# Hybrid decoder block with a PEER layer: the token tiles in groups of 1, 1, 2, 2, 2 instead of 2, 2, 2, 2

### Which function is being tuned?

```python
proj = hn @ w_in                       # 1024 x 5888
att = sliding_window_attention(q_a, k_a, v_a, att_sinks)
ret = chunkwise_retention(q_r, k_r, v_r)
merged = sigmoid(gate_a) * (att @ w_att_branch) + sigmoid(gate_r) * (ret @ w_ret_branch)
h = x + merged @ w_out
# PEER, on rms_norm(h): 8 heads, 128 x 128 product keys, top 16
q = (hf @ w_query).reshape(T, 8, 2, 128)
s1, s2 = einsum(q[:, :, 0], sub_keys_1), einsum(q[:, :, 1], sub_keys_2)
v1, i1 = top_k(s1, 16); v2, i2 = top_k(s2, 16)
top_score, pick = top_k(v1[..., :, None] + v2[..., None, :], 16)
gate = softmax(top_score)
a = einsum('td,thkd->thk', xb, expert_u[ib])          # 128 rows of 4 KB per token
coef = gb * gelu(a)
out = einsum('thk,thkd->td', coef, expert_v[ib])      # 128 rows of 4 KB per token
```

### What does the change do?

The groups are (0), (1), (2, 3), (4, 5), (6, 7). The front of the first group has one tile. Tile 1's front stands between the u units of tile 0, from unit 1 to unit 42, the front of tiles 2 and 3 from unit 26 to 86, that of tiles 4 and 5 from unit 62 to 140; tiles 6 and 7 keep their places. All weights are passed five times, four before. Operations of a front on a one-tile group work on half of the columns or do half of the calls. Gathers, their order against each other and all arithmetic stay.

```diff
 GT = 2
-GROUPS = SEQ // (P * GT)
+TILES_OF = [(0,), (1,), (2, 3), (4, 5), (6, 7)]
+GROUPS = len(TILES_OF)
+PLACE_OF = {tile: (g, t) for g, tiles in enumerate(TILES_OF) for t, tile in enumerate(tiles)}
...
-EARLY_AHEAD = 84
-LATE_AHEAD = 36
-LATE_INTO = 12
+
+FRONT_AT = {1: (1, 23, 26, 42), 2: (26, 57, 62, 86), 3: (62, 96, 108, 140)}
...
+def nt(g):
+    return len(TILES_OF[g])
+
+
+def of_group(g, stages):
+    return [("front", g, s) for s in stages if s[1] is None or s[1] < nt(g)]
+
+
+def passes(g, t):
+
+    return sum(nt(n) > t for n in range(g + 1))
+
+
+def ahead(g, t):
+
+    return max((n for n in range(g) if nt(n) > t), default=None)
...
-    spread([("front", 0, s) for s in LATE[:12]], 0, 1)
-    spread([("front", 0, s) for s in LATE[12:]], 0, 22)
+    spread(of_group(0, LATE[:12]), 0, 1)
+    spread_units(of_group(0, LATE[12:]), 0, 21)
     for g in range(1, GROUPS):
-        u0 = 2 * g * NU
-        spread_units([("front", g, s) for s in EARLY], max(2, u0 - EARLY_AHEAD), u0 - LATE_AHEAD)
-        spread_units([("front", g, s) for s in LATE], u0 - LATE_AHEAD, u0 + LATE_INTO)
-    out = [("front", 0, s) for s in EARLY] + [("load", 0, 0)]
+        u0 = TILES_OF[g][0] * NU
+        e0, l0, k0, l1 = FRONT_AT.get(g, (u0 - 84, u0 - 36, u0 - 20, u0 + 12))
+        spread_units(of_group(g, EARLY), e0, l0)
+        spread_units(of_group(g, LATE[:12]), l0, k0)
+        spread_units(of_group(g, LATE[12:]), k0, l1)
+    out = of_group(0, EARLY) + [("load", 0, 0)]
...
-            if i == 16 and tile + 1 < TILES:
+            if i == (16 if tile > 1 else 26) and tile + 1 < TILES:
                 out.append(("fetch", tile + 1, 0))
...
             def loads(g):
-                for t in range(GT):
-
-                    tile = g * GT + t
-                    if not is_first(g):
-                        sp.wait_ge(stored[t], 32 * g)
-                        sp.wait_ge(filled, fill_count(g - 1, ("hT", t, 0), 1))
-                        sp.wait_ge(dve_made, dve_count(g - 1, ("KR", t, 0), "k"))
+                for t in range(nt(g)):
+                    tile, last_g = TILES_OF[g][t], ahead(g, t)
+                    if g:
+
+                        for place in range(nt(g - 1)):
+                            sp.wait_ge(stored[place], 32 * passes(g - 1, place))
+                            sp.wait_ge(filled, fill_count(g - 1, ("hT", place, 0), 1))
+                        sp.wait_ge(hn_loaded, 1)
+                    if last_g is not None:
+                        sp.wait_ge(dve_made, dve_count(last_g, ("KR", t, 0), "k"))
...
                         for k in range(KD):
-                            last = pe.matmul(bank[:, half * 256:(half + 1) * 256], w[:, k, c0:c0 + P], actT[:, k],
+                            last = pe.matmul(bank[:, half * 256:half * 256 + nt(g) * P], w[:, k, c0:c0 + P],
+                                             actT[:, k, 0:nt(g) * P],
                                              start=(k == 0), stop=(k == KD - 1))
```

More of the change, by code:

```diff
@@ L90, with index_stage @@
 DENSE_FROM = 211
+def nt(g):
[6 more added lines that the diff above has]
+    return max((n for n in range(g) if nt(n) > t), default=None)
+def index_stage(g, t, h):
+    return ("index", None, h)
 def program():
     total = TILES * NU
[L97 to L111, removed]
+    units = []
+    for a in range(total + NU + LAG):
+        if a < total:
+            units.append(("u", a // NU, a % NU))
+        if a >= NU + LAG:
+            units.append(("v", (a - NU - LAG) // NU, (a - NU - LAG) % NU))
     at = {u: p for p, u in enumerate(units)}
@@ L340, in hn @@
         def hn(tile):
-            return retT_hn.rearrange("p (t d) -> p t d", t=GT)[:, tile % GT]
+            return retT_hn.rearrange("p (t d) -> p t d", t=GT)[:, PLACE_OF[tile][1]]
         scores = in_arena("scores").rearrange("p (t s k) -> p t s k", t=GT, s=2 * PH)
@@ L416, in build_block @@
         LAST_USE = {}
[L417 to L425, removed]
+        for g in range(GROUPS):
+            for _, _, s in of_group(g, STAGES):
+                kind, t, n = s
+                name = {"A0": "A0", "A1": "A1", "QR": "QR", "KR": "KR", "WA": "WA"}.get(kind)
+                if kind in ("V", "G", "GA", "GR", "WR", "WO"):
+                    name = f"{kind}{n}"
+                if kind == "query":
+                    name = f"WQ{n // 2}"
+                if name:
+                    LAST_USE[g, name] = s
         def rowed(tile):
@@ L451, in loads @@
                     if name == "WO0":
-                        for t in range(GT):
+                        for t in range(nt(g)):
                             sp.wait_ge(filled, fill_count(g, ("retT", t, 0), 1))
-                            sp.dma_start(xh[:, t], x[bass.ds((g * GT + t) * P, P), :]).then_inc(x_again[t], 16)
+                            sp.dma_start(xh[:, t], x[bass.ds(TILES_OF[g][t] * P, P), :]).then_inc(x_again[t], 16)
                     if n >= WBUFS:
-                        last = LAST_USE[CHUNKS[n - WBUFS][0]]
+                        last = LAST_USE[g, CHUNKS[n - WBUFS][0]]
                         sp.wait_ge(filled, fill_count(g, last, BANKS_OF[last[0]] - 1))
                     elif not is_first(g):
-                        last = LAST_USE[CHUNKS[max(range(n, len(CHUNKS), WBUFS))][0]]
+                        last = LAST_USE[g - 1, CHUNKS[max(range(n, len(CHUNKS), WBUFS))][0]]
                         sp.wait_ge(filled, fill_count(g - 1, last, BANKS_OF[last[0]] - 1))
@@ L488, in _ @@
             for n, (kind, tile, i, j) in enumerate(GATHERS):
-                g, t = tile // GT, tile % GT
+                g, t = PLACE_OF[tile]
                 slot = QN * i + j
                 if kind == "u" and slot % TOPK == 0:
-                    pool.wait_ge(dve_made, dve_count(g, ("index", None, slot // TOPK), "index"))
+                    pool.wait_ge(dve_made, dve_count(g, index_stage(g, t, slot // TOPK), "index"))
                 elif kind == "v" and slot == 0:
@@ L527, in front @@
                 if kind in ("norm", "hT"):
-                    src = hn(g * GT + t)
+                    src = hn(TILES_OF[g][t])
                     if kind == "norm":
@@ L693, in front @@
                     pe.wait_ge(free, drain_count(g, stage))
-                    for tt in range(GT):
+                    for tt in range(nt(g)):
                         for half in range(2):
@@ L701, in front @@
                 elif kind == "turnidx":
-                    pe.wait_ge(dve_made, dve_count(g, ("index", None, PH - 1), "index"))
+                    pe.wait_ge(dve_made, dve_count(g, index_stage(g, t, PH - 1), "index"))
                     bank, free = bank_of(g, stage)
@@ L768, in front @@
                         act.wait_ge(set_up, 5)
-                    act.wait_ge(x_landed[t], g * 32 + 32)
-                    tile = g * GT + t
+                    act.wait_ge(x_landed[t], 32 * passes(g, t))
+                    tile = TILES_OF[g][t]
                     if g:
-                        act.wait_ge(filled, fill_count(g - 1, ("rmix", GT - 1, 0), 3))
+                        act.wait_ge(filled, fill_count(g - 1, ("rmix", nt(g - 1) - 1, 0), 3))
                     act.activation(v_r[:, t], hn(tile), ACT.Square, accum_out=col(SS + t)).then_inc(act_step, 1)
@@ L782, in front @@
                 elif kind == "G":
-                    if g:
-                        act.wait_ge(stored[t], 32 * g)
+                    if passes(g, t) > 1:
+                        act.wait_ge(stored[t], 32 * (passes(g, t) - 1))
                     drain_to(g, stage, 0, g_r[:, t, n * CW:(n + 1) * CW], ACT.Silu)
@@ L866, in front @@
                     if n == 0 and g:
-                        act.wait_ge(dve_made, dve_count(g - 1, ("index", None, PH - 1), "index"))
-                    drain_to(g, stage, 0, scores[:, :, 2 * n:2 * n + 2, :],
-                             view=lambda b: b[:, :].rearrange("p (t s k) -> p t s k", t=GT, s=2))
+                        act.wait_ge(dve_made, dve_count(g - 1, index_stage(g - 1, nt(g - 1) - 1, PH - 1), "index"))
+                    drain_to(g, stage, 0, scores[:, 0:nt(g), 2 * n:2 * n + 2, :],
+                             view=lambda b: b[:, 0:nt(g) * 2 * P].rearrange("p (t s k) -> p t s k", t=nt(g), s=2))
                     act.sem_inc(act_made, 1)
@@ L872, in front @@
                     act.wait_ge(dve_made, dve_count(g, stage, "picks"))
-                    act.activation(expg[:], expg[:], ACT.Exp).then_inc(act_made, 1)
+                    some = slice(0, nt(g))
+                    act.activation(expg[:, some], expg[:, some], ACT.Exp).then_inc(act_made, 1)
             for kind, a, b in PROGRAM:
@@ L903, in _ @@
                 elif kind == "fetch":
-                    act.wait_ge(stored[a % GT], 32 * (a // GT + 1))
+                    act.wait_ge(stored[PLACE_OF[a][1]], 32 * passes(*PLACE_OF[a]))
                     act.wait_ge(hn_loaded, a)
@@ L1171, in front @@
                     if n == 0:
```

(54 more changed lines are left out.)

23 lines of the change are left out of this document (12 added, 11 removed).

### Where does the old version spend its time?

The page is one execution under the profiler, slowest core; times in us unless marked ns, Lnnn a source line. Parts: engine busy times, 40 slices in busy tenths (PEclk is TensorE's granted clock), DMA queues, the critical chain, the costliest instruction groups (busy, mean ns, idle before and its releaser), DMA issues.

```text
span 3594.4 us, 27569 instructions
## 1 busy us (share of the span) xinstructions
PE 2225.6 (62%) x8762; PEld 982.4 (27%) x8762; DVE 1991.6 (55%) x4736; ACT 351.2 (10%) x756; POOL 1954.5 (54%) x2064
## 2 busy tenths in 40 slices
PE   7998777956676687555676687555433333333354
PEld 4545534433232232222332332232100000000011
DVE  2213787665687864454587764454788644444300
ACT  1211122110101210000011210000001000000000
POOL 0001222236556565566656665567777777777775
PEclk9999987987788798767788898876655655555678
DMA  4244765779999999999999999999999999999998
GB/s 164 94 144 170 288 230 200 270 300 407 395 386 397 359 405 405 408 407 409 393 382 405 357 405 405 408 407 410 409 405 404 405 407 405 410 407 409 407 410 347
DMA packets 390047, 1279.01 MB, mean 356 GB/s; under 512 B 35280, under 2 KB 40400, under 8 KB 389904
## 3 DMA queue, kind: packets, MB, share of 16 engines
q0 software_dynamic: 295376, 1075.19, 75.9%
q1 hardware_dynamic: 88912, 181.61, 13.9%
q10 hardware_dynamic: 5616, 20.45, 1.4%
HBM read 1264.53 MB, written 12.58 MB: 355 GB/s over the span
## 4 chain that ended last, share of the span: by engine, by line
PE 31%; DMA 30%; POOL 15%; DVE 14%; issue 8%; ACT 1%; DVEq 0%; POOLq 0%; ACTq 0%; SPq 0%
DMA rows<-in_peer_v,indexT 23%; PE work L520 16%; POOL rows L506 15%; PE vsum L721 9%; DMA rows<-in_peer_u,index_of 7%; DVE rows L1275 5%; PE work L685 3%; PE work L514 1%; DVE arena L950 1%; DVE top_i L948 0%; DVE top_i L954 0%; DVE arena L1088 0%; ACT arena L759 0%; PE work L697 0%; DVE pick_i L948 0%
## 5 line engine op out<-in xcount | busy, mean ns | idle before, releaser
L1275 DVE CUSTOM_DVE_ANT_0 rows<-rows,hn_now 128x1024 f32<-128x1024 f32 x1024 | 1225.0, 1219 | 818.7 <-DMA rows<-in_peer_u,index_of 789.0
L506 POOL DMA_INDIRECT rows<-in_peer_u,index_of x1024 | 972.3, 950 | 1291.4 <-PE vsum L721 409.1
L721 PE MATMUL vsum<-rows,zcoef 128*32 128x512 f32 x4096 | 774.1, 894 | 1035.9 <-DMA rows<-in_peer_v,indexT 1034.4
L506 POOL DMA_INDIRECT rows<-in_peer_v,indexT x1024 | 976.0, 953 | 327.7 <-issue 292.0
L520 PE MATMUL work<-arena 128*128 128x512 f32 (+1 forms) x2176 | 964.4, 600 | 47.4 <-DVEq L1072 18.3
L721 PEld LDWEIGHTS vsum<-rows,zcoef 128*32 128x32 f32 x4096 | 153.9, 141 | 1557.1 <-issue 1552.2
L520 PEld LDWEIGHTS work<-arena 128*128 128x128 f32 x2176 | 419.2, 197 | 580.6 <-issue 549.5
L759 ACT ACTIVATE arena<-work 128x512 f32<-128x512 f32 (+1 forms) x256 | 150.3, 587 | 1469.6 <-PE work L520 515.6
L685 PE MATMUL work<-arena 128*128 128x256 f32 x1024 | 245.8, 401 | 9.7 <-issue 8.9
L685 PEld LDWEIGHTS work<-arena 128*128 128x128 f32 x1024 | 205.3, 204 | 66.9 <-issue 36.4
L514 PE MATMUL work<-const,arena 128*128 128x128 f32 x488 | 89.8, 346 | 204.0 <-DVE arena L1097 64.3
(11 more groups left out here) (137 smaller groups left out, 1207.2 us busy)
## 6 DMA issues: line engine op xcount, KB each, us to landing
arena<-in_w_in SPq DMA_DIRECT2D x44, 2048.0 KB, 13.0
arena<-in_peer_w_query SPq DMA_DIRECT2D x16, 2048.0 KB, 19.7
arena<-in_w_ret_branch SPq DMA_DIRECT2D x8, 2048.0 KB, 15.2
arena<-in_w_out SPq DMA_DIRECT2D x8, 2048.0 KB, 16.0
rows<-in_peer_u,index_of POOLq DMA_INDIRECT x1024, 9.0
rows<-in_peer_v,indexT POOLq DMA_INDIRECT x1024, 9.2
arena<-in_x SPq DMA_DIRECT2D x16, 512.0 KB, 19.7
arena<-in_w_att_branch SPq DMA_DIRECT2D x4, 2048.0 KB, 12.0
```

The costliest lines, as they stand in the source:

```text
L506: pool.indirect_dma_start(rows[:, n % RING], None, table, bass.IndirectOffsetOnAxis(ap=places, axis=0),).then_inc(row_landed[n % RING], 16)
L721: last = pe.matmul(vsum[half][32 * j:32 * j + 32, :], zcoef[:, j, i % 8], rows[:, n % RING, half * CW:(half + 1) * CW], start=(i == 0), st ...
L1275: dve.tensor_tensor_reduce(out=rows[:, n % RING], in0=rows[:, n % RING], in1=hn_now[:], scale=1.0, scalar=0.0, op0=ALU.mult, op1=ALU.add, ...
```

### What were the times without the change?

| what | value |
|---|---|
| time, median of 3 runs | 3596.95 us |
| time of the profiled execution | 3596.75 us |
| its span | 3594.4 us |
| TensorE matmuls busy | 2225.6 us (62%) |
| VectorE busy | 1991.6 us (55%) |
| GpSimd busy (issues the gathers) | 1954.5 us (54%) |
| moved by DMA | 1279.01 MB, mean 356 GB/s |
| gathers' queue, bytes | 1075.19 MB |
| weights' queue, bytes | 181.61 MB |
| mean granted clock of TensorE | 0.77 |

### What was predicted before the run?

The prediction took DMA to set the end, with no gaps from unit 33 on. Its sum was 3597 - 260 (earlier unit 33) + 105 (extra weight pass) + 40 (new gaps) = 3482 us; predicted 3480 us, 3415 to 3545 us 8 times in 10.

### Faster or slower?

Slower: a run takes 0.94% more time than it did.

The kernel after the change takes 3628.54 us, the median of 4 runs (3628.34 to 3631.66), beside 3596.4 us before on the same chips: a ratio of 1.0094, 95% interval 1.0082 to 1.0107. The profiled execution has a span of 3626.0 us.

The account below looks back on a forecast made before the run.

Parts of the forecast that it names:

- the first gather: At the kernel's start: with the first front's TensorE work halved, the first gather comes at 215 us.
- unit 33 at about 540 us, for 260 us won: Early part of the kernel: unit 33 stands at about 540 us instead of 800 with the same bytes moved, 260 us won.
- tile 1's front beside tile 0's u rows: After the first gather and six later queries: tile 1's front takes 230 us beside tile 0's u rows.
- the 60 us from there to unit 33: After tile 1's front: its late part up to unit 33 takes some 60 us.
- the prediction's strongest rival: Tile 1's front: chunks land in over 20 us, unit 33 at about 720 us, end about 3660 us; slower overall 0.06.
- 105 us for the extra pass, all on the path: One more weight pass: 42 MB at 399 GB/s cost about 105 us, all on the path since DMA sets the end.
- 40 us of new gaps: Units 26 to 57, early part of tiles 2 and 3's front: about 40 us of new gaps.
- 330 us of DMA work: Units 26 to 57: their DMA work is about 330 us, beside a front that took 345 us alone.

### Why was the prediction wrong?

**The main cause.** A unit is four gathers of u rows, 32 units make a tile, and from unit 35 on v rows are gathered beside them. The change moves front work out of the time in which the DMA engines had gaps anyway (shares of 0.39 ahead of unit 0 and 0.71 in units 0 to 32) and packs it into units 32 to 96, where u and v rows both need TensorE, VectorE and the DMA engines. Before, these 64 units held 544 projection matmuls, took 781 us and had a DMA share of 1.01; after, they hold 960, take 966 us, and the share is 0.90 and then 0.96. Of these 185 us about 83 are 33 MB more that move there, at the 396 GB/s of the kernel before, and about 102 are gaps of the DMA engines. The loss is more than the 158 us that the kernel leads by at unit 32; with 5 us in the rest it makes the 32 us of the outcome. With the weights' bytes and the projections of tiles 2 and 3's front cut, units 32 to 64 went from 488 to 404 us and the kernel took 3547.4 us; with the same cuts in tiles 4 and 5's front, units 64 to 96 went from 478 to 411 us and it took 3554.7 us. These two cuts take work out, and do not only move it, and they were not made in the kernel before. So they show what the front work costs in these units, and neither that the same work was free in its old place nor that another placement would win it back: with the front of tiles 4 and 5 placed later and over more units, and the last front begun later, units 64 to 96 fell to 449 us, but the kernel took 3667.7 us.

**Right: the first gather.** The prediction put it at 215 us, and the first gather's wait ends at 213 us into the trace, since one tile's front needs 173 us of TensorE until the first unit, and the rest is hand-overs.

**Wrong: unit 33 at about 540 us, for 260 us won.** Unit 33 begins at 661 us, 813 before; at unit 32, which begins at 650 us, 158 us are won. Two terms were mis-sized. The larger is tile 1's front beside tile 0's u rows: 230 us were predicted, and it takes 315 us, from its first weight load at 245 us to the next front's at 560 us. The other is the 60 us from there to unit 33, which are 101 us: the front of tiles 2 and 3 starts in unit 26, and units 26 to 32 take 105 us (545.7 to 650.3), 55 before. In tile 1's front TensorE is busy 202 of 315 us, VectorE 214, and the DMA share is 0.85: nothing is full. A few lines of the timeline of TensorE there (start, length, then the idle time before it and what ended it):

```profile
253.91 13.28 PE L540 MATMUL work<-arena 128*128 128x512 f32 x32 [0.99 <-DVEq L1016]
279.19 9.12 PE L540 MATMUL work<-arena 128*128 128x512 f32 x16 [12.00 <-issue]
...
300.03 8.94 PE L540 MATMUL work<-arena 128*128 128x512 f32 x16 [7.05 <-DVEq L1095]
318.73 3.67 PE L534 MATMUL work<-const,arena 128*128 128x128 f32 x16 [9.76 <-DVE arena L1111]
```

The 12.00 us put down to "issue" end when a chunk lands: the wait ends at 279.2 us, the chunk's landing is at 279.1. The 8 matmuls of one tile use up a chunk in 4 to 5 us, two tiles took twice that, and the chunks here land after 11.9 us (median) in two buffers. The 7 and 9.8 us behind it are waits for VectorE, which also walks the u rows. Both are real and both come out at the end: with an eighth of the fifth pass's bytes the kernel took 43 us less, with tile 0's row sums on 64 of 1024 columns 42 us less, with both 97 us less (3532.0 us). So the prediction's strongest rival, that slow landings hold up tile 1's front and the kernel ends at about 3660 us, had the direction right and half of the mechanism: it went too far with unit 33 at 720 us and with landings of over 20 us, but with one tile per chunk 11.9 us is already too long.

The Trainium skill says that transfers of all issuing engines run on the same 16 DMA engines and interleave (DMA: Bandwidth & Descriptors, section "Issuing engines are not separate DMA queues"). The trace agrees: the 2 MB chunks of the input projection have a median landing of 7.8 us ahead of the gathers, 11.9 us beside tile 0's u rows, and 18.4 us in units 64 to 96.

**Wrong in kind: 105 us for the extra pass, all on the path.** That took the DMA engines to be the limit from unit 33 on. After the change their share is 0.90 and 0.96 in units 32 to 96, and 1.00 and more only behind them. And up to unit 32 it moves 13 MB more (179 MB in all, 167 before), where the engines had gaps. With 37 MB of the fifth pass left out the kernel took 43 us less, all of it ahead of unit 32, and the waits of TensorE's projection matmuls put down to "issue" fell there from 36 us to 4; with 37 MB of tiles 2 and 3's pass left out it took 30 us less. At 399 GB/s each would have been 94 us. Bytes taken out of a stretch with gaps leave larger gaps in part: in units 32 to 64, 27.5 MB less (69 us at 399 GB/s) made 33 us less, and the share fell from 0.90 to 0.82.

**Mis-sized: 40 us of new gaps.** The gaps in units 32 to 96 come to about 102 us. The prediction looked at units 26 to 57 alone, for the front of tiles 2 and 3, set its 345 us beside 330 us of DMA work, and added 40 us. The 330 us were too low: 158.9 MB move in these units, 398 us at 399 GB/s. And front and rows do not overlap that well: the units take 496 us. Each engine walks one list in order, so a v row on TensorE waits behind a front stage and its ring buffer stays taken. GpSimd's waits for TensorE in units 32 to 64, first of the kernel before, then of the kernel after (total, times, longest):

```profile
POOL rows L506 <- PE vsum L721: 77.7, 19, 13.2
```

```profile
POOL rows L526 <- PE vsum L742: 144.3, 24, 17.9
```

The gathers' issues wait 144 us for TensorE to free a buffer, 78 before. Units 64 to 96, in which the prediction saw no loss at all, show the same: 169 us of these waits against 85, and 478 us against 406. Against the predicted 105 + 40 = 145 us behind unit 33 stand 190 us measured (185 and 5).

**The sum.** Predicted -260 + 145 = -115 us. Measured -158 + 190 = +32 us. The direction hung on a difference of two large terms, of which the first was 102 us and the second 45 us off, both to the hopeful side, and the chances (0.92 for faster) did not say so.

The Trainium skill holds that improving a kernel generally means improving its most-contended engine (Perfetto Trace Analysis, section "Identifying Performance Opportunities"). Here the trace agrees only in part. In units 32 to 64 the DMA engines have the highest share, 0.90, and 37 MB less of it gave 30 us; a cut in TensorE's work, busy 0.77, gave the same 30 us; and both together gave 81 us.

### What carries over to other kernels?

When work is moved out of a serial start, ask where it lands: count it per unit of the steady stream, before and after, as with the 544 and 960 projection matmuls here, and look whether the stream had room in those units. A stage shared by fewer tiles keeps its loads and its hand-overs: the front of one tile beside the u rows took 315 us from its first weight load to the next front's, where the front of two tiles took 529 us before (388 to 917 us): 60% and not 50%. And where two resources are both mostly busy under one in-order list, as TensorE (0.77) and the DMA engines (0.90) in units 32 to 64 here, the stretch of 488 us is longer than the work of either, so a sum that takes only the larger of the two is a lower bound.

### What did the runs show of the hardware and was not expected?

The pace of a stretch hardly depends on what went on ahead of it: units 32 to 64 took 488 us after the change and 488 us with the fifth pass's bytes and tile 0's row sums both cut, where unit 32 came 98 us earlier. Units 64 to 96 took 478 us after the change and 476 to 478 us in six of the eight runs with one more edit, all but the two that changed those units' own work or places.

Relief of either of two resources at 0.90 (DMA) and 0.77 (TensorE) gave 30 us each, and 81 us together: 37 MB of weights left out, or half of the projection matmuls of one front, which took TensorE from 376 to 297 us in units 32 to 64. I had expected one of them to carry most of it.
